# Rotary halves in tiles of their own, with results carried to the heads' rows by transfers

## What was changed

The columns of the q and k weights are put in another order on the host: of each pair of tiles the first now holds the first halves (32 columns) of four sub-heads, the second their second halves. VectorE makes four products from a pair of banks and GpSimd subtracts or adds them into two of eight buffers (`turned`). SyncE then carries the four blocks of 32 rows of each buffer to their rows in `QKT`, 128 transfers of 32 rows x 512 bf16 in all, and the first scores wait for the last of them. The permutation matmuls, ScalarE's bf16 copies and the table of negated sines are gone.

```diff
-ROPE = [(4 * half + c, G) for p in range(2) for half in range(2) for G in (2 * p, 2 * p + 1) for c in range(4)]
+ROPE = [(4 * half + c, G) for p in range(2) for half in range(2) for G in (2 * p, 2 * p + 1) for c in (0, 2)]
...
-    o += [("va", t) for t in range(4)] + [("qk", c, 0) for c in range(4)] + [("rot", c, 0) for c in range(4)]
+    o += [("va", t) for t in range(4)] + [("qk", c, 0) for c in range(4)] + [("rot", c, 0) for c in (0, 2)]
     o += [("lam", 1)] + [("va", t) for t in range(4, 8)]
-    turned = []
...
             out.append(("qk", c, G))
-            turned.append((c, G))
-            if len(turned) > 1:
-                out.append(("rot",) + turned.pop(0))
+            if c % 2:
+                out.append(("rot", c - 1, G))
...
-    return o + [("vb", 0)] + [("rot",) + u for u in turned] + [("vb", 1), ("vb", 2)]
+    return o + [("vb", 0), ("vb", 1), ("vb", 2)]
...
-        q16 = [bf16(512) for _ in range(8)]
+        turned = [bf16(512) for _ in range(8)]
...
-            e.wait_ge(s_sin, 3)
+            e.wait_ge(s_sin, 2)
             for g in range(NG):
                 rows, cs = slice(32 * g, 32 * g + 32), slice(g * 512, (g + 1) * 512)
                 for r in range(4):
                     out = slice(32 * r, 32 * r + 32)
                     e.dma_start(out=cos_t[out, cs], in_=ang_c[rows, :]).then_inc(s_cos_t[g], 16)
-                    e.dma_start(out=sin_t[out, cs], in_=(ang_s if r % 2 else ang_p)[rows, :]).then_inc(s_sin_t[g], 16)
-            e.wait_ge(s_rope, 32)
+                    e.dma_start(out=sin_t[out, cs], in_=ang_s[rows, :]).then_inc(s_sin_t[g], 16)
+            for n, (c, G) in enumerate(ROPE):
+                for s in range(2):
+                    u = 2 * n + s
+                    e.wait_ge(s_rope, u + 1)
+                    for i in range(4):
+                        r = 64 * (i % 2) + 32 * s
+                        e.dma_start(out=QKT[r:r + 32, c + i // 2, G * 512:(G + 1) * 512],
+                                    in_=turned[u % 8][32 * i:32 * i + 32, :]).then_inc(s_turned[u % 8], 16)
             e.dma_start(out=BT, in_=bt_d.rearrange("h p j -> p h j")).then_inc(s_btin, 16)
...
                 elif k == "rot":
                     n = ROPE.index(it[1:])
                     c, G = it[1:]
-                    emptied(e, ("qk", c, G), it)
-                    e.tensor_tensor(QKT[:, c, G * 512:(G + 1) * 512], scr[2 * (n % 2)], scr[2 * (n % 2) + 1],
-                                    ALU.add).then_inc(s_rope, 1)
+                    e.wait_ge(s_prod, 2 * n + 2)
+                    if n >= 4:
+                        e.wait_ge(s_turned[2 * n % 8], 64 * (n // 4))
+                    e.tensor_tensor(turned[2 * n % 8], scr[0], scr[1], ALU.subtract).then_inc(s_rope, 1)
+                    emptied(e, ("qk", c, G), ("qk", c + 1, G))
+                    if n >= 4:
+                        e.wait_ge(s_turned[(2 * n + 1) % 8], 64 * (n // 4))
+                    e.tensor_tensor(turned[(2 * n + 1) % 8], scr[2], scr[3], ALU.add).then_inc(s_rope, 1)
...
-                elif k == "rot":
-                    n = ROPE.index(it[1:])
-                    b = claim(it)
-                    e.wait_ge(s_q16, n + 1)
-                    done(e.matmul(PS[b], perm, q16[n % 8], start=True, stop=True), it)
-
                 elif k == "A":
                     m = it[1]
                     kind, g, h, i = ATT[m]
                     if m == 0:
-                        e.wait_ge(s_rope, 32)
+                        for i in range(8):
+                            e.wait_ge(s_turned[i], 256)
...
-                    e.activation(ang_p, ang_s, AF.Sin, scale=-1.0).then_inc(s_sin, 1)
                     e.activation(ang_s, ang_s, AF.Sin).then_inc(s_sin, 1)
                     e.wait_ge(s_le, 2)
                     e.activation(smallf[:, 1:2], smallf[:, 1:2], AF.Exp).then_inc(s_lx, 1)
                     e.activation(smallf[:, 2:3], smallf[:, 2:3], AF.Exp).then_inc(s_lx, 1)
-                elif k == "qk" and it[1] < 8:
-                    n = ROPE.index(it[1:])
-                    b = ready(e, it)
-                    if n >= 8:
-                        ready(e, ("rot",) + ROPE[n - 8])
-                    e.copy(q16[n % 8], PS[b]).then_inc(s_q16, 1)
...
                     cs = slice(G * 512, (G + 1) * 512)
-                    b = ready(e, ("qk", c, G))
-                    e.wait_ge(s_q16, n + 1)
+                    a = ready(e, ("qk", c, G))
+                    b = ready(e, ("qk", c + 1, G))
                     e.wait_ge(s_cos_t[G], 64)
                     e.wait_ge(s_sin_t[G], 64)
-                    if n >= 2:
-                        e.wait_ge(s_rope, n - 1)
-                    empties(e.tensor_tensor(scr[2 * (n % 2)], PS[b], cos_t[:, cs], ALU.mult), ("qk", c, G))
-                    b = ready(e, it)
-                    empties(e.tensor_tensor(scr[2 * (n % 2) + 1], PS[b], sin_t[:, cs], ALU.mult), it)
+                    if n:
+                        e.wait_ge(s_rope, 2 * n - 1)
+                    e.tensor_tensor(scr[0], PS[a], cos_t[:, cs], ALU.mult).then_inc(s_prod, 1)
+                    e.tensor_tensor(scr[1], PS[b], sin_t[:, cs], ALU.mult).then_inc(s_prod, 1)
+                    if n:
+                        e.wait_ge(s_rope, 2 * n)
+                    empties(e.tensor_tensor(scr[3], PS[a], sin_t[:, cs], ALU.mult), ("qk", c, G))
+                    empties(e.tensor_tensor(scr[2], PS[b], cos_t[:, cs], ALU.mult), ("qk", c + 1, G))
...
-    columns = [wi[:, o:o + 512] for o in (1024, 0, 512, 2560, 1536, 2048)]
+    halves = lambda w: w.reshape(D, 2, 4, 2, 32).transpose(0, 1, 3, 2, 4).reshape(D, 512)
+    columns = [wi[:, 1024:1536], halves(wi[:, 0:512]), halves(wi[:, 512:1024])]
+    columns += [wi[:, o:o + 512] for o in (2560, 1536, 2048)]
```

More of the change, by code:

```diff
@@ L282, in psum_plan @@
             chunk_turn[0] += 1
-        elif k in ("va", "vb", "qk", "rot", "dt", "ct", "km", "vt", "kp", "vp", "wo", "tr", "S", "z", "vo",
+        elif k in ("va", "vb", "qk", "dt", "ct", "km", "vt", "kp", "vp", "wo", "tr", "S", "z", "vo",
                    "up", "dn"):
@@ L342, in build_program @@
     cf_d = din("cf32", [128, 8])
-    cb_d = din("cbf", [128, 256], BF16)
+    cb_d = din("cbf", [128, 128], BF16)
     out_d = nc.dram_tensor("out", [S_LEN, D], F32, kind="ExternalOutput").ap()
@@ L375, in build_program @@
         cf = f32(8)
-        cb = bf16(256)
+        cb = bf16(128)
         ones_bf = bf16(128)
@@ L391, in build_program @@
         ident = cb[:, 0:128]
-        perm = cb[:, 128:256]
         invf = cf[:, 0:1]
@@ L509, in build_program @@
         s_sin_t = [sem(f"sin_table{i}") for i in range(NG)]
-        s_q16 = sem("q16")
+        s_prod = sem("rope_products")
+        s_turned = [sem(f"rope_rows{i}") for i in range(8)]
         s_rope = sem("rope_done")
@@ L1427, in _host_constants @@
     ident = np.eye(128, dtype=np.float32)
[L1428 to L1431, removed]
+    cb = ident.astype(ml_dtypes.bfloat16)
     i = np.arange(128)[:, None]
```

## The computation

```python
def rope(x, positions):                        # x: (B, S, heads, 2, 64)
    ...                                        # ang: positions * inv_freq, 32 per head
    cos, sin = jnp.cos(ang), jnp.sin(ang)
    x1, x2 = xf[..., : d // 2], xf[..., d // 2:]
    return jnp.concatenate([x1 * cos - x2 * sin, x2 * cos + x1 * sin], axis=-1)

h = x @ w_in                                   # S = 2048, D_MODEL = 1024
qa, ka, va, qb, kb, vb = jnp.split(h, ...)     # 512 columns each
qa, ka = rope(qa), rope(ka)                    # 4 heads x 2 x 64 columns each
ya = diff_attention(qa, ka, va, ...)
```

## The kernel as it stood

| | us |
|---|---|
| median of 3 runs | 1112.61 (1111.57 to 1112.76) |
| the profiled execution, its own time | 1112.17 |
| its span on the slowest core (core 5) | 1110.6 |
| TensorE busy | 1030.1 (93%) |
| VectorE busy | 559.3 (50%) |
| ScalarE busy | 483.2 (44%) |
| GpSimd busy | 270.5 (24%) |

### One profiled run, no edit

The page is one execution under the profiler, slowest core; times in us unless marked ns, Lnnn a source line. Parts: engine busy times, 40 slices in busy tenths (PEclk is TensorE's granted clock), DMA queues, the critical chain, the costliest instruction groups (busy, mean ns, idle before and its releaser), DMA issues.

```text
span 1110.6 us, 19111 instructions; the slowest of 8 cores (1104.8 to 1110.6 us)
## 1 busy us (share of the span) xinstructions
PE 1030.1 (93%) x6704; PEld 519.9 (47%) x6704; DVE 559.3 (50%) x896; ACT 483.2 (44%) x613; POOL 270.5 (24%) x264
## 2 busy tenths in 40 slices
PE   4899999999988677899998999999999999999995
PEld 1344455655865344444444444444444444444442
DVE  3364345444566765567574464333333333335788
ACT  2233465665667688355376758200320031013344
POOL 3254203012131200046358766700000000000002
PEclk9999999999989677899999999999999999999998
DMA  9903402020856720300004202222140314020122
GB/s 147 212 20 66 87 1 39 1 40 1 134 96 134 178 71 2 114 1 1 1 1 76 39 14 64 36 41 47 30 76 1 50 28 76 1 38 1 76 114 114
DMA packets 16108, 63.07 MB, mean 57 GB/s; under 512 B 2320, under 2 KB 3600, under 8 KB 11920
## 3 DMA queue, kind: packets, MB, share of 16 engines
q0 software_dynamic: 7056, 38.28, 20.5%
q1 hardware_dynamic: 8960, 23.56, 6.1%
HBM read 89.62 MB, written 8.39 MB: 88 GB/s over the span
## 4 chain that ended last, share of the span: by engine, by line
PE 80%; DVE 7%; issue 5%; ACT 4%; DMA 2%; POOL 1%; DVEq 0%; ACTq 0%; POOLq 0%
PE psall L739 62%; PE psall L848 5%; PE psall L957 3%; PE psall L819 3%; PE psall L827 2%; PE psall L860 2%; PE psall L764 2%; DMA arena<-xt 2%; DVE psall L1280 1%; PE psall L925 1%; ACT arena L1040 1%; DVE arena L1190 1%; ACT arena L1070 1%; ACT arena L1045 1%; PE psall L745 1%
## 5 line engine op out<-in xcount | busy, mean ns | idle before, releaser
L739 PE MATMUL psall<-arena 128*128 128x512 bf16 (+1 forms) x3488 | 756.9, 375 | 8.6 <-DVE arena L1264 3.8
L739 PEld LDWEIGHTS psall<-arena 128*128 128x128 bf16 x3488 | 338.7, 98 | 393.7 <-issue 20.0
L1103 ACT ACTIVATE arena<-psall 128x1024 f32<-128x1024 f32 x64 | 65.2, 1024 | 306.3 <-PE psall L739 305.8
L1040 ACT ACTIVATE arena<-psall 128x1024 bf16<-128x1024 f32 (+1 forms) x144 | 132.7, 978 | 53.1 <-PE psall L819 52.8
L1359 DVE TENSOR_TENSOR arena<-arena,psall 128x1024 bf16<-128x1024 f32 x64 | 77.9, 1221 | 133.5 <-ACT arena L1103 133.5
L651 POOL TENSOR_TENSOR arena<-arena 128x1024 f32<-128x1024 f32 x32 | 75.4, 2356 | 92.8 <-ACT arena L1075 92.8
L645 POOL DMA_DIRECT2D arena<-wp x29 | 16.2, 559 | 308.9 <-PE psall L739 299.0
L1045 ACT ACTIVATE arena<-psall 128x1024 bf16<-128x1024 f32 (+1 forms) x72 | 70.3, 1001 | 22.6 <-DVE psall L1280 22.2
L848 PE MATMUL psall<-arena 128*128 128x129 bf16 x1088 | 77.9, 223 | 1.8 <-DVE arena L1190 1.5
L653 POOL TENSOR_TENSOR arena<-arena 128x1024 f32<-128x1024 f32 x32 | 75.3, 2353 | 4.6
L848 PEld LDWEIGHTS psall<-arena 128*128 128x128 bf16 x1088 | 65.2, 99 | 19.4 <-issue 15.0
(11 more groups left out here) (116 smaller groups left out, 810.8 us busy)
## 6 DMA issues: line engine op xcount, KB each, us to landing
arena<-wp POOLq DMA_DIRECT2D x30, 1024.0 KB, 9.7
arena<-x SPq DMA_DIRECT2D x4, 2048.0 KB, 10.0
out<-arena SPq DMA_DIRECT2D x15, 512.0 KB, 2.7
arena<-lnp SPq DMA_DIRECT2D x3, 1024.0 KB, 8.4
arena<-wp POOLq DMA_DIRECT2D x8, 256.0 KB, 17.7
arena<-xt POOLq DMA_DIRECT2D x8, 256.0 KB, 21.7
arena<-xt POOLq DMA_DIRECT2D x2, 1024.0 KB, 45.6
arena<-arena SPq DMA_DIRECT2D x32, 64.0 KB, 10.0
```

The source lines that it names most:

```text
L739: i = e.matmul(out, lhs, rhs, start=n == 0, stop=n == len(pairs) - 1)
L1040: empties(e.activation(p[:, :, 0:w], pspair(b)[:, :, 0:w], AF.Exp, scale=0.125), it)
L1103: e.activation(rl[n % 2].rearrange("p (t n) -> p t n", t=2), pspair(b), AF.Relu).then_inc(s_relu, 1)
```

## Forecast, written ahead of the run

The prediction took TensorE to bound the projection stage; its gain of about 11 us would be spent waiting for SyncE's queue, and the sum of 0 to +3 us gave 1113.3 us, range 1105 to 1119.

## Measured

Slower: a run takes 0.92% more time than it did.

The changed kernel takes 1122.48 us (median of 4, 1121.16 to 1124.82) against 1112.68 us of before on the same chip: 1.0092 times, 95% interval 1.0074 to 1.011. It is slower by about 10 us, outside the range that was forecast (1105 to 1119).

What follows compares the result with a forecast made beforehand.

Steps and rivals of the forecast that it cites:

- That SyncE's queue would be what the scores wait for: Projection stage: SyncE issues a pair's eight transfers in 5.0 us, TensorE needs 3.5 us, so SyncE falls behind.
- The queue's time, 128 x 0.62 = 79 us: SyncE's issues from about 40 us lead to 119 us; early starving and landing make 122 us.
- the roughly 11 of the forecast: Before the first scores: the 11 us TensorE gains are spent waiting for the transfers.
- a few transfers more: Projection stage: loads on the same DMA engines can delay some transfers further; no size given.
- the way to the other side: Issues of 0.45 us or less: last rows land at about 114 us, kernel about 1105 us; chance of over 0.2% faster 0.32.
- That TensorE would come to the scores about 11 us earlier: Projection stage: without permutations and the early wait, TensorE reaches the first scores about 11 us before 122.26 us.
- The 28 permutations: Projection stage: TensorE loses 28 permutation products of 0.22 us each, 6.2 us.
- the 4.9 of the forecast: Stage start: four permutations between 35.19 and 40.11 us and the 3.4 us wait behind them go, about 4.9 us.
- That four pairs of buffers hold the lag: Projection stage: the buffers hold SyncE's lag, about 12 us at most, so TensorE isn't stopped before the scores.
- 2 us for a landing: End of SyncE's queue: the transfers take an estimated 2 us to land before the first scores.
- 1 to 2 us for TensorE's lower clock after the idle time: After the wait for the scores: longer idling adds 1 to 2 us of TensorE at the lower clock.

## Review

### Why the prediction was wrong

The main cause of the 10 us loss is the number of transfers in one engine's queue: 128 of them, issued by SyncE at 0.70 us each almost without a pause from 41.2 to 130.7 us, while TensorE was through with its projections at 116.3 us and waited 16.3 us for the last rows. With the transfers alone left out the kernel took 0.9911 times the time of before instead of 1.0092. With half the bytes, 64 transfers gave 0.9965 and 128 gave 1.0099. With all 128 divided between SyncE and ScalarE it was 0.999.

- **That SyncE's queue would be what the scores wait for.** Right. The prediction foresaw that it needs more time for a pair (5.0 us) than TensorE (3.5 us), and that TensorE's gain would be spent waiting. The trace shows a queue that issues over the whole stage, and an even division between two engines took back 11 us. The Trainium skill ("DMA: Bandwidth & Descriptors", Issuing engines are not separate DMA queues) says that issuing from several engines only saves the time of starting a transfer, which "is usually small relative to the DMA itself". The first half agrees: that time was just what was to be saved. The second doesn't hold for this shape: 0.63 us to issue against 1.8 us to land where the DMA engines are quiet, and the issues of one engine come one after another while the landings overlap.
- **The queue's time, 128 x 0.62 = 79 us: the term that failed.** It was to end at 119 us. It took 89.5 us, from 41.2 to 130.7, and with it the idle time before the scores became 16.3 us instead of the roughly 11 of the forecast. The usual step was read well: from 79.4 to 89.6 us 17 issues started, 0.64 us apart, which makes 2 of the missing 10 us. About 7 us are single slow issues: 16 of the 128 took 0.71 to 1.82 us instead of 0.59, 14 of them while inputs or weights were being loaded. So from 50.0 to 59.9 us only 12 issues started, 0.90 us apart, and from 89.6 to 109.7 us 29 did, 0.72 us apart. About 1 us are short pauses. The prediction named the loads as a small extra ("a few transfers more") and gave them no time in the sum, though in the kernel before the first transfers of the cosine and sine tables had taken up to 2.05 us each to issue while loads ran:

```profile
17.57 2.05 SPq L597 DMA_DIRECT2D arena<-arena  x1
```

  Most issues in loaded stretches took the usual 0.59 us all the same, and no run changed the loads, so what lengthens single issues stays open.
- **"If an issue of half the bytes takes 0.45 us or less", the way to the other side.** It didn't: 0.59 us is the usual issue with 64 KB, 32 KB and 16 KB alike.
- **That TensorE would come to the scores about 11 us earlier.** Right in size. With the transfers left out, the first scores start 11.2 us earlier in the median of the 8 cores (112.7 against 123.9). In the changed kernel the projections end 9 us earlier in the median (114.6 against 123.7). On the slowest cores of the two traces it was only 6 us, 116.3 against 122.3, but these are two different cores, and that of the changed kernel ran 20 us of the stage at a granted clock of 0.81, which costs an estimated 3.7 us. The 28 permutations were sized well: on the slowest core of the kernel without transfers, the stretch from the first projection of the second token group to the scores is 70.1 us with 2.5 us of waiting in it, 67.6 us, against 73.5 us before, so 5.9 us for the 6.2 that were forecast. That stretch began at a median of 49.8 us before, at 43.6 without transfers and at 42.6 in the changed kernel, so the start gained 6 to 7 us for the 4.9 of the forecast. Against it, the slowest core of each new kernel waits 2.2 to 3.7 us for the weights of the last value projections, a wait that the kernel before with its longer stage didn't have.
- **That four pairs of buffers hold the lag, so that TensorE isn't stopped before the scores.** TensorE wasn't, but GpSimd was, for 16.3 us in total, by buffers whose transfers hadn't landed, up to 20.6 us after their issue in the loaded first stretch. The longest such wait ended at 64.02 us:

```profile
64.02 1.26 POOL L681 TENSOR_TENSOR arena<-arena 128x512 bf16<-128x512 f32 x1 [8.35 <-DMA arena<-arena]
```

  It cost the queue only 0.4 us, because SyncE had just issued what it had. But it was a second limit at the same place: a faster queue would have stood still there, as SyncE's did for 8.6 us when it had 64 transfers in all and for 10.3 us when ScalarE issued the other 64. The prediction had 2 us for a landing and left this out.
- **1 to 2 us for TensorE's lower clock after the idle time.** The rows show it: the granted clock was 0.50, the lower of its two levels, from 130 to 134 us, after the 16 us of idling, and the first scores took 0.93 us for eight where four had taken 0.34. But in the trace of before, too, the clock had fallen here (0.70 from 126 to 130 us). Behind the first scores the kernel takes 984.8 us in the median of the cores against 983.8; a difference of 1 us is well inside the spread of the cores before (982.4 to 988.4), so its share in the loss can't be told.

### What to carry to other kernels

When work of a compute engine is replaced by many small transfers, count the transfers of each issuing engine, multiply by the step between issues seen in the trace, and compare with the time in which they must go: here half the bytes in the same number of transfers gained nothing. Take the step from stretches with the same load on the DMA engines, for a full queue passes slow issues on to the end. Then count the buffers: the time from issue to landing, 1.8 us in quiet stretches and up to 23 us behind loads here, sets when a buffer is free again. A second issuing engine took back 11 of the 20 us here; in what was left landings were the longest pieces of the chain. Fewer transfers helped as well (64 instead of 128, 15 us), and the engine time that is saved is only worth what the next late input (here a weight load) leaves of it.

### What the runs showed of the hardware

The usual step between issues of transfers from SBUF to SBUF was 0.62 to 0.64 us, for 16, 32 and 64 KB and for SyncE and ScalarE (four in 2.44 us), of which the issue itself took 0.57 to 0.59. SyncE's loads from HBM in the kernel before, 0.5 to 256 KB at its start and 1024 KB at 121.9 us, were issued in 0.38 to 0.43 us each. The time from issue to landing of a 32 KB transfer was 1.8 us in quiet stretches and 13.0 to 20.6 us for those issued before 50 us in the changed kernel, at a DMA share of about 1.0.

TensorE's clock had a third value in the trace of the changed kernel, on core 4 (us from the span's start; busy us of PE with its matmuls, and further on the granted clock, PEclk, ahead of the DMA share and GB/s):

```profile
42.00:44.00 2.00, 2.00 (x9) 0.88 (x9) 0.00 (x0) 1.15 (x3) 0.56 (x2) 0.81 1.02 164
...
56.00:60.00 4.00, 4.00 (x17) 1.66 (x16) 1.98 (x4) 0.00 (x0) 0.00 (x0) 0.82 0.99 224
60.00:64.00 4.00, 4.00 (x20) 1.84 (x19) 0.00 (x0) 0.00 (x0) 0.00 (x0) 1.00 0.85 197
```

At 0.81 to 0.82 the engine was busy without a gap before and during, and started 17 products in 4 us instead of 20. That is neither of the two levels, 0.50 and 1.00 (1.2 and 2.4 GHz). In this stage it came three times on cores 4 and 5 (8.1, 6.5 and 5.3 us), once on cores 6 and 7 (5.9 us) and never on cores 0 to 3, and the traces of the other five kernels don't have it anywhere. So it isn't the loss: the run with 128 transfers of 16 KB lost as much without it. The Trainium skill ("TensorE: Matmul & The Clock Gate", Seeing it yourself) describes a peak-current limiter that takes a whole die to 13/16 of the clock, 81.2%, and holds it there while the load lasts. The value agrees. The holding doesn't: on core 4 the clock was back at 1.00 from 60 to 100 us with the engine as busy.
